# A two-block transformer kernel: where ScalarE starts its scan tables, how many attention items go in a step, and when the first expert dots are taken

### What is the reference?

```python
def peer_mixer(xn, w_query, sub_keys, u_tab, v_tab):
    q = (xt @ w_query).reshape(t, PEER_HEADS, 2, PEER_KEY_DIM // 2)
    s = jnp.einsum('thkd,hknd->thkn', q, sub_keys)
    vals, idx = lax.top_k(s, PEER_TOPK)                  # 16 of 128, twice a head
    cand = (vals[:, :, 0, :, None] + vals[:, :, 1, None, :]).reshape(t, PEER_HEADS, 256)
    best, pos = lax.top_k(cand, PEER_TOPK)
    ...
    a = jnp.einsum('cd,ced->ce', xb, u_tab[eb])          # the "dots"
    w = gb * jax.nn.gelu(a, approximate=False)
    return jnp.einsum('ce,ced->cd', w, v_tab[eb])        # the "mix"

def first_block(x, ...):                                 # 512 tokens, width 1024
    u_s5, q, k, v, gate_logits = jnp.split(rms_norm(h, ln1_g) @ w_in, splits, axis=-1)
    y_s5 = s5_mixer(u_s5, ...) @ w_s5_branch
    y_attn = sliding_window_attention(q, k, v, ...) @ w_attn_branch
    h = h + (g_s5 * y_s5 + g_attn * y_attn) @ w_out
    return h + peer_mixer(rms_norm(h, ln2_g), ...)

def second_block(x, ...):                                # for each of 2 layers
    x = x + 0.5 * swiglu(rms_norm_2(x, ffn1_norm), ffn1_w13, ffn1_w2)
    oa, ob, oc = diff_attention(...), window_gqa(...), mla(...)
    x = x + jnp.sum(gates * proj_of(oa, ob, oc), axis=2) @ w_out
    x = x + 0.5 * swiglu(rms_norm_2(x, ffn2_norm), ffn2_w13, ffn2_w2)
```

### Which lines change?

Start: ScalarE works the scan's exponentials between the squares of the first norm, and makes the first tile's half-angle tables ahead of reading the fifth chunk beside the scan. Attention: two items a step and half a gate chunk at a time, in the first block and in the second block's window attention. PEER's start: the last two query chunks run side by side, with the first token block's vectors between their halves; half of the row buffers over the operands are free from then on; the picks of the third and fourth heads go between the first dots. PEER's end: single diagonals for the last 12 picks (4 before) and the last block's sum in two halves. Branches b and c of the second block keep their products in the banks rather than in a work tile. The helpers turn_1, values_1, turn_b and values_b hold the code that stood in the loops.

```diff
         RING_ROWS = ["o0", "o1", "o2", "o3", "work", "w1", "w3", "w0", "w2", "x0", "x1", "x2", "x3"]
-        FIRST_ROWS = RING_ROWS[:5] + ["raw"] + RING_ROWS[5:]
+        FIRST_ROWS = RING_ROWS[:5] + ["raw", "w1", "w3", "x0", "x2", "w0", "w2", "x1", "x3"]
...
+                elif row_of[n] == "x0":
+
+                    gp.wait_ge(x_half_read, 1)
...
+            for j in range(0, pairs + 6, 2):
+                if j < pairs:
...
+                if j >= 6:
+                    values_1(j - 5)
                 if 4 <= j < pairs + 4:
-                    i = j - 4
-                    pe.wait_ge(prob_ready.sem, prob_ready.at(i + 1, None))
-                    wait_turn(None)
-                    for b in range(1 - item_1(i)[1], NB):
-                        mm = pe.transpose(turn[:, b * P:(b + 1) * P], p_tile_1(i)[:, b * P:(b + 1) * P], ident[:])
-                    mm.then_inc(turned.sem, 1)
+                    turn_1(j - 4)
                 if j < pairs:
-                    linear(AT_1["gate_a"], j // 4, None, normed, share=(j % 4, 4))
-                if j >= 5:
-                    i = j - 5
-                    h, g = item_1(i)
-                    r = 64 * (h % 2)
-                    if i % 4 == 0:
-                        wait_total(None)
-                    pe.wait_ge(turn_read.sem, turn_read.at(4 + i + 1, None))
-                    for n in range(2):
-                        qb = 2 * g + n
-                        nk = min(qb + 1, 2)
-                        for b in range(nk):
-                            k = 2 * n + 2 - nk + b
-                            mm = pe.matmul(total[r:r + 64, qb * P:(qb + 1) * P], v1[:, qb + 1 - nk + b, (h // 4) * 64:(h // 4) * 64 + 64],
-                                           pt1[:, i % 2, k * P:(k + 1) * P], start=b == 0, stop=b == nk - 1)
-                    if i % 4 == 3:
-                        mm.then_inc(summed.sem, 1)
+                    linear(AT_1["gate_a"], j // 4, None, normed, share=(j // 2 % 2, 2))
+                if 4 <= j < pairs + 4:
+                    turn_1(j - 3)
+                    values_1(j - 4)
...
+                    if tc == NB - 1 and k == KD // 2:
+                        mm.then_inc(p_turn, 1)
...
-            linear(query, 6, None, normed)
-            pe.wait_ge(*read_at(query, 4, None))
-            pe.wait_ge(*read_at(query, 5, None))
-            token_vectors(0)
-            linear(query, 7, None, normed)
+            pe.wait_ge(w_split.sem, w_split.at(query.tile0 + 8, None))
+            for k in range(KD):
+                if k == KD // 2:
+                    pe.wait_ge(*read_at(query, 4, None))
+                    pe.wait_ge(*read_at(query, 5, None))
+                    token_vectors(0)
+                c = slice(k * P, (k + 1) * P)
+                for j in (6, 7):
+                    b, k_use = chunk_bank(query, j)
+                    slot = (query.tile0 + j) % RING
+                    if k == 0:
+                        pe.wait_ge(acc_read[b].sem, acc_read[b].at(k_use, None))
+                    pe.matmul(bank[b][:], wh[:, slot, c], xh[:, k, :], start=k == 0, stop=False)
+                    pe.matmul(bank[b][:], wh[:, slot, c], xl[:, k, :], start=False, stop=False)
+                    mm = pe.matmul(bank[b][:], wl[:, slot, c], xh[:, k, :], start=False, stop=k == KD - 1)
+                    if k == KD // 2 - 1 and j == 7:
+                        mm.then_inc(x_half_read, 1)
+                    if k == KD - 1:
+                        mm.then_inc(product.sem, 1)
...
+                for s in range(0, items_b + 6, 2):
+                    if s < items_b:
...
+                    if s >= 6:
+                        values_b(s - 5)
...
-                        linear(AT_L["gate_b"], s // 4, l, normed, share=(s % 4, 4))
+                        linear(AT_L["gate_b"], s // 4, l, normed, share=(s // 2 % 2, 2))
+                    if 4 <= s < items_b + 4:
+                        turn_b(s - 3)
+                        values_b(s - 4)
...
-            norm(KD, None, lambda k: x[:, k, :], lambda k: (x_loaded[k // (KD // 2)], 16), D, operand_hi, scan_scalars)
+            act.activation(warm[:], eps[:], ACT.Square)
+            norm(KD, None, lambda k: x[:, k, :], lambda k: (x_loaded[k // (KD // 2)], 16), D, operand_hi,
+                 {1: scan_step, 3: scan_decay, KD: scan_turns})
...
-            read_beside(0)
-            act.wait_ge(loaded, LOADS)
-            act.activation(cc_neg[:], cc[:, 1, :, :], ACT.Copy, scale=-1.0)
+            read_beside(0, 0, BEFORE_S5 - 1)
             act.wait_ge(s5_start, 1)
+
+            act.wait_ge(summed.sem, summed.at(bb_turned, None))
...
             half_turns(0)
+            read_beside(0, BEFORE_S5 - 1)
+            act.wait_ge(loaded, LOADS)
+            act.activation(cc_neg[:], cc[:, 1, :, :], ACT.Copy, scale=-1.0)
...
 
-                act.wait_ge(p_mixed, (tc + 1) * PICKS)
                 if tc > 0:
 
                     act.wait_ge(p_turn, tc)
-                act.activation(kept[:], summing, ACT.Copy).then_inc(p_kept, 1)
+                if tc < NB - 1:
+                    act.wait_ge(p_mixed, (tc + 1) * PICKS)
+                    act.activation(kept[:], summing, ACT.Copy).then_inc(p_kept, 1)
+                    return
+                act.wait_ge(p_mixed_half, 1)
+                act.activation(kept[:, 0:T], summing[:, 0:T], ACT.Copy).then_inc(p_kept, 1)
+                act.wait_ge(p_mixed, NB * PICKS)
+                act.activation(kept[:, T:2 * T], summing[:, T:2 * T], ACT.Copy).then_inc(p_kept, 1)
 
             gate_exp(0)
-            gate_exp(1)
             for q in range(WINDOWS):
                 act.wait_ge(p_gate, q + 1)
-                sizes = [QUAD] * (WINDOW // QUAD) if q < WINDOWS - 1 else [QUAD] * (WINDOW // QUAD - 1) + [1] * QUAD
+                sizes = [QUAD] * (WINDOW // QUAD) if q < WINDOWS - 1 else [QUAD] * (WINDOW // QUAD - 3) + [1] * (3 * QUAD)
                 for g, size in enumerate(sizes):
                     n0 = q * WINDOW + sum(sizes[:g])
                     act.wait_ge(p_dot, n0 + size)
@@ -1536,6 +1596,8 @@
                         act.activation(diag[:, n % DIAGS, :], ident[:], ACT.Copy, scale=weight[:, n:n + 1]).then_inc(p_diag, 1)
                     if g == 0 and q % 4 == 0 and q > 0:
                         keep(q // 4 - 1)
+                    if g == 3 and q == 0:
+                        gate_exp(1)
...
-            for q, heads in ((0, (0,)), (0, (1,)), (1, both)):
-                pick_keys(q, heads)
-                pick_pairs(q, heads)
-                pick_experts(q, heads)
+            for h in both:
+                pick_keys(0, (h,))
+                pick_pairs(0, (h,))
+                pick_experts(0, (h,))
             gates_of(0)
-            gates_of(1)
+            read_scores(2)
             dve.tensor_copy(next_gain[:], lc_all[:, 0:KD])
             for q in range(WINDOWS):
                 tc = q // 4
@@ -2159,20 +2227,37 @@
                         gates_of(q + 1)
                     if g == 1 and q % 4 == 1 and tc > 0:
                         add_block(tc - 1)
-                    if q + 2 < WINDOWS:
+                    if q == 0:
+                        if g == 1:
+                            pick_keys(1)
+                        if g == 2:
+                            pick_pairs(1)
+                        if g == 3:
+                            pick_experts(1)
+                        if g == 4:
+                            gates_of(1)
+                            pick_keys(2)
+                        if g == 5:
+                            pick_pairs(2)
+                        if g == 6:
+                            pick_experts(2)
+                    elif q + 2 < WINDOWS:
                         if g == 2:
                             pick_keys(q + 2)
                         if g == 4:
                             pick_pairs(q + 2)
                         if g == 6:
                             pick_experts(q + 2)
-            dve.wait_ge(p_turn, NB)
-            for k in range(KD):
-                c = PEER_OUT + k
-                part = x[:, k, (NB - 1) * P:NB * P]
-                dve.tensor_tensor(part, part, duo[(NB - 1) % 2][:, k * P:(k + 1) * P], ALU.add).then_inc(acc_read[c % 4].sem, 1)
-            settle()
-            for k in range(KD):
+            for half in range(2):
+                dve.wait_ge(p_turn, NB + half)
+                for k in range(4 * half, 4 * half + 4):
+                    c = PEER_OUT + k
+                    part = x[:, k, (NB - 1) * P:NB * P]
+                    dve.tensor_tensor(part, part, duo[(NB - 1) % 2][:, k * P:(k + 1) * P], ALU.add).then_inc(acc_read[c % 4].sem, 1)
+                settle()
+                if half == 0:
+                    low_and_add(0, None, next_gain[:, 0:1])
+            for k in range(1, KD):
                 low_and_add(k, None, next_gain[:, k:k + 1])
...
+                        elif br == "b":
```

(145 more changed lines are left out.)

1 line of the change is left out of this document (removed).

### What does the profiler show before the change?

How to read it: one execution, slowest core, us unless ns; L and a number is a source line. 1 busy time by engine, 2 the same in 40 slices (tenths; PEclk the granted TensorE clock), 3 DMA queues, 4 the chain that set the end, 5 groups by cost and what they waited for, 6 DMA issues and landing times.

```text
span 4461.5 us, 50533 instructions
## 1 busy us (share of the span) xinstructions
PE 4125.1 (92%) x15840; PEld 2814.7 (63%) x15840; DVE 2284.9 (51%) x4440; ACT 1312.1 (29%) x2895; POOL 2272.5 (51%) x3002
## 2 busy tenths in 40 slices
PE   7999987877887888899999999999999999999998
PEld 4467853333333333388876677888888867768887
DVE  6967586777767676533135544332232164435332
ACT  2224222222222222333223323332332233323322
POOL 4334743333333333466664365665656645447664
PEclk8999999899999999999999999999999999999999
DMA  5112289999999999722321122223323312212222
GB/s 138 48 50 88 81 318 427 427 427 427 427 427 426 427 418 427 294 100 97 96 90 58 46 97 65 96 94 96 98 96 96 96 60 71 69 57 95 99 95 84
DMA packets 158294, 806.08 MB, mean 181 GB/s; under 512 B 17232, under 2 KB 21760, under 8 KB 92544
## 3 DMA queue, kind: packets, MB, share of 16 engines
q0 software_dynamic: 73728, 536.90, 28.6%
q1 hardware_dynamic: 79648, 260.15, 17.8%
q10 hardware_dynamic: 4704, 6.42, 0.8%
HBM read 798.17 MB, written 5.24 MB: 180 GB/s over the span
## 4 chain that ended last, share of the span: by engine, by line
PE 68%; DMA 15%; DVE 12%; DVEq 2%; issue 2%; ACT 1%; POOL 0%; ACTq 0%; POOLq 0%; SPq 0%
PE bank L732 17%; PE bank L734 17%; PE bank L733 17%; PE bank L1075 6%; DMA rows_w<-in_peer_uv,expert 5%; DMA rows_x<-in_peer_uv,expert 5%; DMA rows_o<-in_peer_uv,expert 3%; PE bank L821 1%; DVE rows_w L2156 1%; DVE rows_o L2156 1%; DVE rows_x L2156 1%; PE bank L1177 1%; DVE hst L1929 1%; DMA work<-in_peer_uv,expert 1%; DMA raw<-in_w 1%
## 5 line engine op out<-in xcount | busy, mean ns | idle before, releaser
L607 POOL TENSOR_TENSOR wl<-raw,wh 128x256 fp32r<-128x256 f32 (+1 forms) x1952 | 1529.2, 813 | 611.9 <-ACT wh L1570 579.0
L732 PE MATMUL bank<-xh,wh 128*128 128x512 f32 x2368 | 945.8, 399 | 4.9 <-POOL wl L607 3.3
L734 PE MATMUL bank<-xh,wl 128*128 128x512 f32 x2368 | 925.4, 391 | 0.0
L733 PE MATMUL bank<-xl,wh 128*128 128x512 f32 x2368 | 924.1, 390 | 0.0
L732 PEld LDWEIGHTS bank<-xh,wh 128*128 128x128 f32 x2368 | 445.6, 188 | 147.9 <-issue 50.2
L1570 ACT ACTIVATE wh<-raw 128x1024 fp32r<-128x1024 f32 x296 | 312.2, 1056 | 703.1 <-PE bank L734 534.9
L734 PEld LDWEIGHTS bank<-xh,wl 128*128 128x128 f32 x2368 | 445.3, 188 | 95.0
L733 PEld LDWEIGHTS bank<-xl,wh 128*128 128x128 f32 x2368 | 446.0, 188 | 89.0 <-issue 1.9
L2188 DVE TENSOR_TENSOR work<-bank,rstd 128x512 f32<-128x512 f32 x176 | 121.3, 691 | 537.3 <-PE bank L734 535.9
L1075 PE MATMUL bank<-rows_w,diag 128*128 128x512 f32 x624 | 317.2, 659 | 83.5 <-ACT diag L1536 83.5
L1075 PE MATMUL bank<-rows_o,diag 128*128 128x512 f32 x640 | 314.2, 641 | 78.1 <-ACT diag L1536 78.1
(11 more groups left out here) (423 smaller groups left out, 6217.1 us busy)
## 6 DMA issues: line engine op xcount, KB each, us to landing
raw<-in_w_l SPq DMA_DIRECT2D x324, 512.0 KB, 3.2
raw<-in_w SPq DMA_DIRECT2D x58, 512.0 KB, 3.3
raw<-in_w_l SPq DMA_DIRECT2D x64, 448.0 KB, 3.3
raw<-in_w_l SPq DMA_DIRECT2D x48, 256.0 KB, 2.6
raw<-in_w SPq DMA_DIRECT2D x16, 256.0 KB, 2.6
bias_scratch<-brow ACTq DMA_DIRECT2D x1, 3072.0 KB, 33.1
raw<-in_uq_l SPq DMA_DIRECT2D x8, 384.0 KB, 2.9
rows_o<-in_peer_uv,expert POOLq DMA_INDIRECT x160, 19.4
```

The costliest lines, as they stand in the source:

```text
L607: last = gp.tensor_tensor(wl[:, slot, c], raw[:, rslot, c], f32(wh[:, slot, c]), ALU.subtract)
L732: pe.matmul(bank[b][:], wh[:, slot, c], ah, start=k == 0, stop=False)
L733: pe.matmul(bank[b][:], wh[:, slot, c], al, start=False, stop=False)
L734: mm = pe.matmul(bank[b][:], wl[:, slot, c], ah, start=False, stop=k == last)
```

### What were the times without the change?

| | us |
|---|---|
| median of 3 runs (lowest, highest) | 4463.36 (4462.41, 4465.34) |
| the profiled execution's own time | 4463.61 |
| its span | 4461.5 |
| busy: PE, VectorE, ScalarE, GpSimd | 4125.1 (92%), 2284.9 (51%), 1312.1 (29%), 2272.5 (51%) |
| software-dynamic DMA queue (the expert gathers) | 536.90 MB in 73728 packets |

### What happened to the run time?

The edit hardly moved the run time (-0.23%).

The changed kernel takes 4452.27 us, the median of 9 runs (4447.4 to 4454.6), against 4462.41 us (9 runs, 4458.7 to 4466.34) for the kernel before: ratio 0.9977, 95% interval 0.9968 to 0.9986. The profiled execution's span went from 4461.5 to 4448.0 us.

A forecast was written before the change was run, and what follows sets the result against it. PEER was taken as bound by its gathers (536.9 MB at 427 GB/s, 1257 us), the rest by nearly always busy TensorE. Terms 4.5 + 1.5 + 5 + 1 + 4 = 16 us gave 4447 us, range 4436 to 4459.

The forecast's parts named there:

- the first norm: Start of the kernel: the table loads at the first norm may give 1 to 2 us; 1.5 us in the sum.
- the attentions: Two items a step save about 32 changes between small products and gate matmuls in each of three stages: 4 us in all.
- the scan's start: Making the tables before ScalarE reads chunks ahead should fill most of TensorE's idle time: 4 to 5 us, 4.5 in the sum.
- PEER's entry: Three 10 us stretches of starved gathers miss 11 us; two more row buffers free early win back about half, 5 us.
- PEER's end: The last block's sum taken in halves at the end of PEER gives about 1 us.
- The gap of TensorE: At the start of the scan TensorE does 0.21 us of work in 7 us while ScalarE reads chunks ahead of the tables.
- The upper estimate of 4 us a stage: Attentions: first gate matmul behind small ones took 0.35 us against 0.23; about 32 changes saved give up to 4 us a stage.
- the discount: Attentions: up to 4 us a stage cut to 4 us in all, since the new order leaves ScalarE's copies less time.
- The way in which it would have ended slower: PEER's start: 17 us of picks between first dots starve the gathers throughout, attentions gain nothing: about 4473 us; chance of slower 0.08.

### Why was the prediction right in sum, and where its terms were off?

The direction and the range held: 4447 us was forecast in a range of 4436 to 4459, and 4452.27 us was measured. The forecast gain of 16 us became 10.1 us in the medians (6.2 to 14.3 by the ratio's interval times 4462.41) and 13.6 us in the profiled executions. That the sum came so near is in part luck: of its terms the first norm and the attentions were 3.7 us too small, the scan's start and PEER's entry and end 6.2 us too large.

**The main cause is the work ahead of the gathers: 8.3 of the 13.6 us.** 6.1 were won before the first attention, 2.2 from its first scores to PEER's first sub-key scores, 3.0 between PEER's first sub-key scores and its last dot, and 2.7 in the second block; PEER's end lost 0.5. With ScalarE's new order at the start as the only change, the kernel took 4458.23 us against 4462.91, ratio 0.9988 (0.9979 to 0.9997); in its profiled execution, the shortest of 11, the first gather came 8.1 us and the last expert dot 9.0 us sooner. With PEER's changes as the only ones the ratio was 0.9991, its interval up to 1.0. PEER's 512 gathers run at 417 to 427 GB/s in either kernel once they are under way, so what brings the first gather forward brings the end forward.

**The first norm was undersized: 1.5 us forecast, 4.3 measured.** The prediction counted only table loads of ScalarE that the new order puts elsewhere. ScalarE's timeline, before and then after (L1275 and L1319 are the norm's root with its table load, L1372 and L1424 the first copy of a finished chunk):

```profile
22.88 1.28 ACT L1275 ACT_TABLE_LOAD   x1
24.17 0.69 ACT L1275 ACTIVATE rstd<-bank,small 128x512 f32<-128x512 f32 x1
...
42.56 1.28 ACT L1372 ACTIVATE u<-bank 128x512 f32<-128x512 f32 x2 [3.58 <-PE bank L755]
```

```profile
15.36 1.28 ACT L1319 ACT_TABLE_LOAD   x1
16.66 0.69 ACT L1319 ACTIVATE rstd<-bank,small 128x512 f32<-128x512 f32 x1
17.36 1.28 ACT L1414 ACT_TABLE_LOAD   x1
...
38.29 1.28 ACT L1424 ACTIVATE u<-bank 128x512 f32<-128x512 f32 x2 [3.33 <-PE bank L760]
```

The root came at 16.66 us instead of 24.17: before, it stood behind the scan's exponentials, the waits for VectorE between them and the sines with their own table load; now the sines' load (17.36) is behind it. The first chunk was copied 4.3 us sooner (38.29 instead of 42.56); over all seven profiles it was 37.0 to 38.3 with the new order and 42.6 to 43.6 with the old. The loads themselves take 1.28 us each. The Trainium skill gives 1283 ns for one in "ScalarE: Activation LUTs", section "What ACT_TABLE_LOAD costs", and 2.66 us for a whole switch, with a drain of 1380 ns. The traces agree on the load but not on the switch: the one to the root took 1.3 us, from the end of the activation before (15.35) to the start of the root (16.66).

**The scan's start was oversized: 4.5 us forecast for making its tables ahead of reading the chunks, 1.8 measured (6.1 less 4.3).** From the first copied chunk to the first scores the seven profiles show 312.6 and 313.9 us with the old order and 309.9 to 312.7 with the new: 1.8 us less in the mean, and 4.1 at most. The gap of TensorE was read rightly, 0.21 us busy in 7 before and 6.55 after. What was missed is that the work pulled forward would run beside GpSimd's weight splits. VectorE's four products of the first scan tile, before and then after:

```profile
106.33 0.69 DVE L1929 TENSOR_TENSOR hst<-e_c,zs 128x512 f32<-128x512 f32 x1
106.94 1.29 DVE L1929 TENSOR_TENSOR hst<-e_s,zs 128x512 f32<-128x512 f32 x2
108.14 0.68 DVE L1929 TENSOR_TENSOR hst<-e_c,zs 128x512 f32<-128x512 f32 x1
```

```profile
95.26 1.05 DVE L1992 TENSOR_TENSOR hst<-e_c,zs 128x512 f32<-128x512 f32 x1
96.23 2.34 DVE L1992 TENSOR_TENSOR hst<-e_s,zs 128x512 f32<-128x512 f32 x2
98.50 1.52 DVE L1992 TENSOR_TENSOR hst<-e_c,zs 128x512 f32<-128x512 f32 x1
```

They end at 108.8 and 100.0 us, 8.8 us apart, so 4.5 us beyond the first norm's gain were there at the end of the first tile. But the same products took 2.5 us before and 4.8 after, and the whole tile on VectorE 12.2 us before and 16.2 after (from 96.63 and 83.79 us). The second tile took 11.4 and 15.5 us, which left 4.7 us of the lead. GpSimd after, at that time:

```profile
94.15 3.88 POOL L609 TENSOR_TENSOR wl<-raw,wh 128x256 fp32r<-128x256 f32 x4
97.98 1.49 POOL L627 CAST wh<-raw 128x1024 fp32r<-128x1024 f32 x1
99.61 3.04 POOL L609 TENSOR_TENSOR wl<-raw,wh 128x256 fp32r<-128x256 f32 x4
```

Before, its splits paused from 102.9 to 109.2 us, when these products ran, and from 113.1 to 120.3; after, they went on until 114.4 with one pause of 2.1 us. In the changed kernel with ScalarE's exponential for PEER moved forward they paused from 104.9 to 111.7 us, and there the second tile took 11.5 us. From the third tile on the lead is 5.2 to 6.3 us. No run was made without this overlap, so its share in the loss is read from the traces alone. The Trainium skill ("SBUF — State Buffer", section "SBUF: two separate sides") says that a VectorE operation with two SBUF inputs and a GpSimd operation reading SBUF exclude each other. The traces agree in kind: the products have two SBUF inputs, and 0.69 us grew to 1.05 and 1.52 us beside GpSimd's subtractions.

**PEER's entry: 5 us forecast, 3.0 measured.** From the first sub-key scores to the last dot it took 1298.8 and 1299.7 us in the two profiles with the old entry and 1296.7 to 1298.6 in the four with the new one. The step that failed is that two more row buffers free before the query layer ends would win back half of the time in which the gathers starve. All 14 rows of the first round are fetched before any is freed, in either kernel, so issuing two of them sooner only moves the gap. GpSimd's last gather of the first round and the next one, before:

```profile
609.05 0.94 POOL L655 DMA_INDIRECT rows_x<-in_peer_uv,expert  x1 [0.30 <-issue]
620.67 0.94 POOL L655 DMA_INDIRECT rows_o<-in_peer_uv,expert  x1 [10.68 <-PE bank L1075]
```

Before, the next gather waited 10.68 us for a freed row, and in the changed kernel still 11.09 us (597.81 to 609.83). What shortened the way is the first dot, 10.8 us sooner in time and 2.5 us sooner counted from the first sub-key scores (45.06 us before, 42.58 after). That it would come only little sooner, since ScalarE's first exponential stands behind its copies of the last two query chunks, was forecast rightly, and it is what still held the first freed row: with that exponential moved ahead of the two copies, the wait fell to 0.92 us, the gathers moved 410 GB/s instead of 331 from 592 to 617 us, the last dot came 5.0 us sooner, and the kernel took 4446.89 us, ratio 0.9963 (0.9949 to 0.9977), an interval that overlaps with the changed kernel's.

**PEER's end: 1 us forecast for the last sum in halves, a loss of 0.5 measured.** By itself the new end does more than forecast: VectorE's last additions begin 5.0 us after the start of the last dot (1851.98 to 1856.96), where they began 9.6 us after it (1863.31 to 1872.88). It comes to nothing because a wait was not in the sum: GpSimd has to split the next stage's first weights, and the drain behind the last gather holds it until that gather has landed. GpSimd's last gather and its first work behind it, before and then after:

```profile
1842.57 0.93 POOL L655 DMA_INDIRECT rows_o<-in_peer_uv,expert  x1 [0.79 <-PE bank L1075]
1867.77 0.19 POOL L619 TENSOR_TENSOR small<-small 128x1 f32<-128x1 f32 x1 [24.27 <-PE bank L1075]
```

```profile
1831.25 0.94 POOL L660 DMA_INDIRECT rows_o<-in_peer_uv,expert  x1 [0.78 <-PE bank L1107]
1856.44 0.19 POOL L621 TENSOR_TENSOR small<-small 128x1 f32<-128x1 f32 x1 [24.25 <-PE bank L1107]
```

Both times it resumes 4.46 us after the start of the last dot (1863.31 and 1851.98). Before, TensorE's first matmul of the next stage waited 4.40 us for that split and then went at VectorE's pace; after, it waits 10.2 us for the split. TensorE's waits for it (engine, line, waited for: us, times, longest), before and then after:

```profile
PE bank L753 <- POOL wl L607: 4.4, 1, 4.4
```

```profile
PE bank L758 <- POOL wl L609: 10.2, 1, 10.2
```

With one drain of GpSimd taken out the hold moved to the next drain; with both out the wait was gone, and the stretch from the last dot to the sum of squares for the next stage's norm took 22.0 us instead of 28.3 (27.8 before). Even then only 2.0 us were left over, counted from the first sub-key scores to the second block's first value product, the last dot having come 1.9 us later, for which no run shows a cause.

**The attentions, two items a step: 4 us forecast, 2.2 in the first block and up to 2.7 in the second measured.** From the first scores to PEER's first sub-key scores it took 206.3 to 206.4 us in each of the four profiles with two items a step and 208.4 to 208.6 in the three with one. The upper estimate of 4 us a stage was too high, the discount about right. The estimate took 0.12 us a change from a row that is no gate matmul: at 560.83 us TensorE works PEER's query layer, behind eight small sums. In the first attention of the kernel before, a gate matmul behind transposes starts at 400.26 us and the next one 0.32 us later, where others follow in 0.23; 32 changes of 0.09 us make 2.9 us, an estimate nearer to the 2.2 measured. In the second block this is not told apart from the branches' products being kept in the banks; no run separates them.

**The way in which it would have ended slower**, the picks of the third and fourth heads between the first dots holding back the freeing of rows, did not come about: from the first dot to the first gather into a freed row it took 12.0 us in either kernel, and in stretches of 25 us from 617 us on the gathers ran at 424 GB/s or more.

### What carries over to other kernels?

When a long stretch runs at the pace of its transfers, look for gains ahead of the first transfer and in the wait for the first freed buffer. Here 8.1 us ahead of the first gather came out as 9.0 us at the last dot, and 10.2 us less waiting for the first freed row as 5.0 us. Filling a ring sooner that is filled once before anything is freed only moved the gap here: find what holds the first release, here one ScalarE instruction placed behind two copies it does not need. At a seam sum the chains of all engines that the next stage needs, since one left out can take the gain.

### What did the runs show of the hardware that was not expected?

A drain of GpSimd behind indirect gathers held it until the last of them had landed: it resumed 4.46 us after the start of the last dot, which waits for the last row, in the traces before and after, 24.27 and 24.25 us after it had issued that gather. In the run with PEER's parts alone it stood 22.55 us and yet resumed 4.45 us after the last dot, so this is no fixed time. With the first drain out the second released its subtraction 4.29 us after it (1852.91 to 1857.20), 13.43 us after the cast it stood behind. With a semaphore in their place the two splits ran while gathers were still in flight, 2.78 us for each four subtractions.
